# Block 2's attention keys and values as two split units, and a new order of the units around them

**Profiler page.** One profiled execution on the slowest core, in us unless ns is written; L12 is line 12 of the kernel. 1 busy time (PEld: TensorE's weight loads), 2 busy tenths in 40 slices (PEclk: granted clock), 3 DMA queues, 4 the chain that ended last, 5 costly groups with the idle time before them and its releaser, 6 DMA issues. The chain is left out here.

```text
span 2252.1 us, 33220 instructions
## 1 busy us (share of the span) xinstructions
PE 2138.9 (95%) x13056; PEld 1891.8 (84%) x13056; DVE 827.3 (37%) x1843; ACT 1057.2 (47%) x2036; POOL 1601.2 (71%) x1279
## 2 busy tenths in 40 slices
PE   5999999996889999999999999999999999999998
PEld 5888899795878899898677888998887787889996
DVE  3332465066531466072312173331242220553321
ACT  2344566453244566444452375544444522665443
POOL 5396798892377688988794507898897854348887
PEclk9899999997999999999999899999999999999999
DMA  5644355542034376445345413555443445215553
GB/s 208 136 177 150 114 188 186 202 168 75 1 113 174 125 240 210 169 159 187 137 163 174 150 39 113 187 188 184 171 174 129 168 152 187 75 47 179 187 187 122
DMA packets 217703, 343.17 MB, mean 152 GB/s; under 512 B 8618, under 2 KB 124426, under 8 KB 217420
## 3 DMA queue, kind: packets, MB, share of 16 engines
q1 hardware_dynamic: 205552, 331.21, 42.6%
q10 hardware_dynamic: 11995, 9.84, 2.2%
HBM read 336.83 MB, written 4.19 MB: 151 GB/s over the span
## 5 line engine op out<-in xcount | busy, mean ns | idle before, releaser
L1339 POOL TENSOR_TENSOR w_lo<-ring,w_hi 128x512 fp32r<-128x512 f32 x1184 | 1541.4, 1318 | 540.6 <-ACT w_hi L1445 486.1
L1445 ACT ACTIVATE w_hi<-ring 128x512 fp32r<-128x512 f32 x1184 | 742.2, 632 | 871.4 <-PE bank L699 353.2
L699 PE MATMUL bank<-x_hi,w_hi 128*128 128x256 f32 x2080 | 595.2, 286 | 14.7 <-POOL w_lo L1339 7.7
L702 PE MATMUL bank<-x_lo,w_hi 128*128 128x256 f32 x2080 | 592.2, 285 | 0.0
L703 PE MATMUL bank<-x_hi,w_lo 128*128 128x256 f32 x2080 | 591.9, 285 | 0.0
L699 PEld LDWEIGHTS bank<-x_hi,w_hi 128*128 128x128 f32 x2080 | 403.0, 194 | 18.3 <-DVE E L2336 7.3
L702 PEld LDWEIGHTS bank<-x_lo,w_hi 128*128 128x128 f32 x2080 | 403.1, 194 | 0.2
L703 PEld LDWEIGHTS bank<-x_hi,w_lo 128*128 128x128 f32 x2080 | 402.9, 194 | 0.0
L724 PE MATMUL bank<-w_hi,x_hi 128*128 128x512 f32 x720 | 291.3, 405 | 16.2 <-POOL w_lo L1339 12.8
L728 PE MATMUL bank<-w_hi,x_lo 128*128 128x512 f32 x720 | 283.4, 394 | 0.0
L727 PE MATMUL bank<-w_lo,x_hi 128*128 128x512 f32 x720 | 283.3, 393 | 0.0
(11 more groups left out here) (313 smaller groups left out, 2396.7 us busy)
## 6 DMA issues: line engine op xcount, KB each, us to landing
ring<-in_w_in SPq DMA_DIRECT2D x72, 1024.0 KB, 6.6
ring<-in_ffn_w_up SPq DMA_DIRECT2D x44, 1024.0 KB, 7.7
ring<-in_w_ffn_in SPq DMA_DIRECT2D x44, 1024.0 KB, 6.8
ring<-in_ffn_w_down SPq DMA_DIRECT2D x20, 1024.0 KB, 6.0
ring<-in_w_ffn_out SPq DMA_DIRECT2D x20, 1024.0 KB, 6.3
ring<-in_xattn_wkv SPq DMA_DIRECT2D x16, 1024.0 KB, 6.3
ring<-in_w_o_ret SPq DMA_DIRECT2D x16, 1024.0 KB, 6.0
ring<-in_od_w_in SPq DMA_DIRECT2D x12, 1024.0 KB, 7.2
```

The source lines that it names most:

```text
L699: m = mm(out_, view(w_hi)[:, k, :], x_hi[:, 4 * kh + k, :], start=start, stop=False)
L702: mm(out_, view(w_hi)[:, k, :], x_lo[:, 4 * kh + k, :], start=False, stop=False)
L1339: tt(view(w_lo), src, view(w_hi), ALU.subtract).then_inc(w_lo_ready, 1)
L1445: return A(o, i_, ACT.Copy, **kw)
```

**Starting point.**

- time, median of 3 runs: 2253.94 us (2252.58 to 2255.69)
- the profiled execution: 2253.9 us, span 2252.1 us
- mean granted clock of TensorE: 0.975
- PE busy: 2138.9 us (95%)
- ACT busy: 1057.2 us (47%)
- POOL busy: 1601.2 us (71%)
- DVE busy: 827.3 us (37%)

**Reference program.**

```python
h = rms_norm(x, norm_mix_g[i])
proj = h @ w_in[i]
q_r, k_r, v_r, g_r, q_n, kv_n, gate_n, m_a, m_b = jnp.split(proj, cuts, axis=-1)
...                                    # retention
y_ret = (jax.nn.silu(g_r) * o_r) @ w_o_ret[i]
kv = kv_n.reshape(B, T, 6, NSA_KV_GROUPS, NSA_HD)      # 6 * 2 * 64 = 768 channels
o_n = nsa(q_n.reshape(B, T, NSA_HEADS, NSA_HD),
          kv[:, :, 0], kv[:, :, 1], kv[:, :, 2], kv[:, :, 3], kv[:, :, 4], kv[:, :, 5],
          jax.nn.sigmoid(gate_n).reshape(B, T, NSA_HEADS, 3),
          cmp_pos_k[i], cmp_pos_v[i], cmp_w1_k[i], cmp_w2_k[i], cmp_w1_v[i], cmp_w2_v[i], rel_bias)
y_nsa = o_n.astype(x.dtype) @ w_o_nsa[i]
mixed = (jax.nn.sigmoid(m_a) * y_ret + jax.nn.sigmoid(m_b) * y_nsa) @ w_out[i]
```

**Change tried.** The three key and value units become two split units. `kk` holds the 512 channels that are wanted channel-major (k_c, v_c, k_s, k_w), `vv` the 304 that are wanted token-major (v_s, v_w and the gates); its pieces are 304 wide. The order becomes `kk`, `qn0`, `cmp_k`, `vv`, `cmp_v`, `qn1`, `mb0`, `mb1`. The turning of the hidden units and the compressed keys and values are computed inside `qn1`, the compressed scores inside `mb0`. The zeros of the attention's buffers are written by VectorE, not GpSimd, and block 2 no longer makes `xnT`.

```diff
@@ -60,6 +60,7 @@
 HELD = 4
 
 
+VALUES = 304
 Q_R, K_R, V_R, G_R, Q_N, KV_N, GATE_N, M_A, M_B = 0, 1024, 2048, 4096, 6144, 7168, 7936, 7984, 9008
 
 
@@ -482,14 +483,23 @@
                 cols(units, f"{L}ma{j}", w, M_A + j * 512, 512)
             for j in range(4):
                 rows(units, f"{L}oret{j}", I["w_o_ret_2"][i], j * 512, 4)
-            cols(units, f"{L}kv_a", w, KV_N, 384)
-            cols(units, f"{L}kv_b", w, KV_N + 384, 128)
-            cols(units, f"{L}kv_c", w, KV_N + 512, 304)
-            for j, n in enumerate("kv"):
+            def compression(n):
                 v = lambda s: ring[:, s, :].rearrange("p (k n) -> p k n", k=16)
                 src = I[f"cmp_w1_{n}_2"][i].rearrange("(k p) n -> p k n", p=P)
                 unit(units, f"{L}cmp_{n}", [(lambda s, a=a, v=v: v(s)[:, a:a + 8, :], src[:, a:a + 8, :]) for a in (0, 8)])
-                cols(units, f"{L}qn{j}", w, Q_N + j * 512, 512)
+
+            def two_ranges(name, width, *ranges):
+
+                v = lambda s: ring[:, s, 0:KT * width].rearrange("p (k n) -> p k n", k=KT)
+                unit(units, name, [(lambda s, o=o, n=n: v(s)[:, :, o:o + n], w[:, c:c + n].rearrange("(k p) n -> p k n", p=P))
+                                   for o, c, n in ranges])
+
+            two_ranges(f"{L}kk", 512, (0, KV_N, 384), (384, KV_N + 512, 128))
+            cols(units, f"{L}qn0", w, Q_N, 512)
+            compression("k")
+            two_ranges(f"{L}vv", VALUES, (0, KV_N + 384, 128), (128, KV_N + 640, 176))
+            compression("v")
+            cols(units, f"{L}qn1", w, Q_N + 512, 512)
             for j in range(2):
                 cols(units, f"{L}mb{j}", w, M_B + j * 512, 512)
             for j in range(2):
@@ -502,12 +512,14 @@
 
 
         BY_CHANNELS = {f"{L}up{j}" for L in range(4) for j in range(FF_UNITS)} | {"eq", "ek", "odq", "odk", "odv"} \
-            | {f"{L}{n}{j}" for L in (2, 3) for n in ("qr", "kr", "qn") for j in range(2)} \
+            | {f"{L}{n}{j}" for L in (2, 3) for n in ("qr", "kr", "qn") for j in range(2)} | {"2kk", "3kk"} \
             | {f"{L}{n}{j}" for L in (0, 1) for n in ("xq", "xkv") for j in range(2)}
         BY_TOKENS = {"ev", "ep", "ozu", "ozv", "odg"} | {f"{L}{n}{j}" for L in (0, 1) for n in ("mix", "xo") for j in range(2)} \
             | {f"{L}xkv{j}" for L in (0, 1) for j in (2, 3)} | {f"{L}{n}{j}" for L in (2, 3) for n in ("vr", "gr") for j in range(4)} \
             | {f"{L}{n}{j}" for L in (2, 3) for n in ("ma", "mb", "onsa", "out") for j in range(2)}
         BY_ROWS = {f"{L}down{j}" for L in range(4) for j in range(DOWN_UNITS)} | {f"{L}oret{j}" for L in (2, 3) for j in range(4)}
+        NARROW = {"2vv", "3vv"}
+        BY_TOKENS |= NARROW
         SPLIT = BY_CHANNELS | BY_TOKENS | BY_ROWS
         AFTER_NORM = {"eq"} | {f"{L}up0" for L in range(4)} | {"2qr0", "3qr0"}
         FIRST_ROWS = {f"{L}down0" for L in range(4)} | {f"{L}oret0" for L in (2, 3)}
@@ -556,6 +568,8 @@
                 k, n = row_part(name, p)
                 p0 = 2 * k + n
                 return ring[:, s, p0 * PIECE:(p0 + 1) * PIECE], held
+            if name in NARROW:
+                return ring[:, s, p * VALUES:(p + 1) * VALUES], lambda v: v[:, p % HELD, 0:VALUES]
             return ring[:, s, p * PIECE:(p + 1) * PIECE], held
 
         RMS = ["0m", "mem", "0x", "0f", "1m", "1x", "1f", "leave", "2m", "2f", "3m", "3f", "out"]
@@ -706,6 +720,7 @@
 
             def split_token_major(name, x_hi, x_lo, key=None, second_half=None, after=None, made=None):
                 b0 = 2 * (index[name] % 2)
+                n = VALUES if name in NARROW else PIECE
                 for t in range(TT):
                     B.take(pe, (name, "t", t), b0 + t)
                 for k in range(KT):
@@ -721,11 +736,12 @@
                     view = piece_of(name, 0, k)[1]
                     for t in range(TT):
                         hi, lo = x_hi[:, k, t * P:(t + 1) * P], x_lo[:, k, t * P:(t + 1) * P]
-                        m = mm(bank[b0 + t][:, :], hi, view(w_hi), start=k == 0, stop=False)
+                        acc = bank[b0 + t][:, 0:n]
+                        m = mm(acc, hi, view(w_hi), start=k == 0, stop=False)
                         if t == 0:
                             m.then_inc(piece_started, 1)
-                        mm(bank[b0 + t][:, :], hi, view(w_lo), start=False, stop=False)
-                        m = mm(bank[b0 + t][:, :], lo, view(w_hi), start=False, stop=k == KT - 1)
+                        mm(acc, hi, view(w_lo), start=False, stop=False)
+                        m = mm(acc, lo, view(w_hi), start=False, stop=k == KT - 1)
                         if k == KT - 1:
                             m.then_inc(full[b0 + t], 1)
 
@@ -1180,57 +1196,65 @@
                     for t in range(TT):
                         B.wait_emptied(pe, ("rT", L, u, t))
                 rows_projection(f"{L}oret", 4, rt_hi, rt_lo, 16, ready)
-                pe.wait_ge(xn_ready, 2 + i)
-                channel_major(f"{L}kv_a", xnT, tiles=3, width=384)
-                token_major(f"{L}kv_b", xnT, n=P, width=P)
-                channel_major(f"{L}kv_c", xnT, tiles=1, width=304, finish=False)
-                token_major(f"{L}kv_c", xnT, c0=P, n=176, width=304, banks=(4, 5))
-
-                pe.wait_ge(*ND.after("x", i))
-                for j, n in enumerate("kv"):
-                    s, _ = unit_at(f"{L}cmp_{n}")
+                channel_major(f"{L}kk", x_parts)
+                channel_major(f"{L}qn0", x_parts)
+
+                def hidden_units(j):
+
+                    if j == 0:
+                        pe.wait_ge(*ND.after("x", i))
+                    s, _ = unit_at(f"{L}cmp_{'kv'[j]}")
                     B.take(pe, ("hid", L, j), 6)
                     for lp in range(16):
                         m = mm(bank[6][0:2 * N_CMP, 0:256], n_x[j][:, lp, :], ring[:, s, lp * 256:(lp + 1) * 256],
                                start=lp == 0, stop=lp == 15)
                     m.then_inc(full[6], 1)
                     unit_done()
-                    if j == 0:
-                        channel_major(f"{L}qn0", x_parts)
-                for j in range(2):
-                    B.wait_emptied(pe, ("hid", L, j))
-                B.take(pe, ("hidT", L), 7)
-                for j in range(2):
+
+                def turn_hidden():
+
+                    for j in range(2):
+                        B.wait_emptied(pe, ("hid", L, j))
+                    B.take(pe, ("hidT", L), 7)
+                    for j in range(2):
+                        for c in range(2):
+                            m = tr(bank[7][:, (2 * j + c) * 30:(2 * j + c + 1) * 30], n_hid[j][:, c * P:(c + 1) * P], ident[0:30, 0:30])
+                    m.then_inc(full[7], 1)
+
+                def compressed():
+
+                    B.wait_emptied(pe, ("hidT", L))
+                    pe.wait_ge(layer_loads, i * 32 + 32)
+                    B.take(pe, ("kc", L), 4)
                     for c in range(2):
-                        m = tr(bank[7][:, (2 * j + c) * 30:(2 * j + c + 1) * 30], n_hid[j][:, c * P:(c + 1) * P], ident[0:30, 0:30])
-                m.then_inc(full[7], 1)
-                B.wait_emptied(pe, ("hidT", L))
-                pe.wait_ge(layer_loads, i * 32 + 32)
-                B.take(pe, ("kc", L), 4)
-                for c in range(2):
-                    m = mm(bank[4][0:NSA_HD, 0:30], n_w2[:, 0, c, :], n_hT[:, 0, c, :], start=c == 0, stop=c == 1)
-                m.then_inc(full[4], 1)
-                B.take(pe, ("vc", L), 5)
-                for g in range(2):
-                    for c in range(2):
-                        m = mm(bank[5][0:N_CMP, g * NSA_HD:(g + 1) * NSA_HD], n_hT[:, 1, c, g * N_CMP:(g + 1) * N_CMP], n_w2[:, 1, c, :],
-                               start=c == 0, stop=c == 1)
-                m.then_inc(full[5], 1)
-                channel_major(f"{L}qn1", x_parts)
-
-                B.wait_emptied(pe, ("kc", L))
-                for j in range(2):
-                    for q in range(2):
-                        B.wait_emptied(pe, (f"{L}qn{j}", q))
-                B.take(pe, ("cs", L), 6)
-                for t in range(TT):
-                    for a in range(NSA_HEADS):
-                        m = mm(bank[6][:, (t * NSA_HEADS + a) * N_CMP:(t * NSA_HEADS + a + 1) * N_CMP],
-                               n_qT[:, a // 2, t * P:(t + 1) * P], n_kc[:, 2 * (a // 8) + a % 2, 0:N_CMP], start=True, stop=True)
-                m.then_inc(full[6], 1)
-
-                for j in range(2):
-                    token_major(f"{L}mb{j}", x_parts)
+                        m = mm(bank[4][0:NSA_HD, 0:30], n_w2[:, 0, c, :], n_hT[:, 0, c, :], start=c == 0, stop=c == 1)
+                    m.then_inc(full[4], 1)
+                    B.take(pe, ("vc", L), 5)
+                    for g in range(2):
+                        for c in range(2):
```

(135 more changed lines are left out.)

**Effect.** About level: a run takes 0.47% less time than it did.

| | before | after |
|---|---|---|
| time, median of 6 runs each | 2254.38 us (2252.58 to 2255.69) | 2242.78 us (2240.11 to 2245.40) |
| ratio, 95% interval | | 0.9953 (0.9942 to 0.9963) |
| the profiled execution, its span | 2253.9 us, 2252.1 us | 2240.45 us, 2238.5 us |
| PE, POOL busy | 2138.9, 1601.2 us | 2129.1, 1624.9 us |

The kernel became 11.6 us faster by the medians, 0.5%. The same stage after the change, in windows: the channel-major keys with the first query unit, the first compression, the token-major values, the second compression with the wait behind it, the second query unit, the start of the first gate unit with the scores in it, and the rest of the gate units. The columns are those of the earlier trace rows.

The account below looks back on a forecast made before the run. TensorE, busy 95% of the span, was taken as the bound. A gain of 7.5 us per layer, 15 for both, less about 1.5 us for the bank flip, gave 13.5 us: 2240.5 us, within 2233 to 2248.

Parts of the forecast that it names:

- The keys and values: Key and value stage of each layer: split products, 11.4 us channel-major plus 7 us token-major, gaining 6.5 us per layer.
- The waits: TensorE idle in each layer's key, value and compression stage: 4 of 4.3 us go, about 1 plus 2 us come.
- The old 4.3 us: TensorE idle at the first compression with its query-weight wait (2.4 us) and two later stretches (1.9 us); 4 should go.
- the two forecast new waits: Per layer: second compression's weights about 1 us late; first gate piece perhaps 2 us, as ScalarE empties compressed keys and values first.
- The small score products: Small score matmuls, at clock 0.59, moved into a gate unit: their price stays the same.
- The bank flip: First layer's output projection opens banks the last attention head still uses, after one unit fewer: about 1.5 us lost.
- The zeros of the attention's buffers on VectorE: Zeros, 5.6 us on GpSimd, go to VectorE, with over 10 us of room before the compression's input: no cost.
- The strongest way to be slower: GpSimd (32 more subtractions) and two-slot ring fall behind; six units per layer wait some 2 us: near 2262 us; slower 0.03.

**Why the prediction was right in its time, and what was wrong inside it.**

The forecast was 13.5 us gained, to 2240.5 us; measured were 11.6 us, to 2242.78 us.

**The main cause** of the 11.6 us gained is the kind of product of the keys and values. With the new units and the new order kept, and only these products whole float32 again, the kernel took 2253.67 us, as the kernel before (2253.41 us beside it, ratio 1.0003). The products alone are about 3.9 us per layer of this in the trace (14.0 us for 11.65 and 8.4 us for 7.1, and a gap of 0.3); the rest of what comes back is a longer wait ahead of the second query unit and small score products that ran longer at TensorE's half clock of 1.2 GHz (mean clock 0.72 and 0.61 in the two layers). The new order and the new units alone gained nothing net. A plain product with one 128 x 128 weight tile and 256 columns took 10.5 us / 24 = 0.44 us, the three split ones together 11.65 us / 32 = 0.36 us, a ratio of 1.20. The Trainium skill's page "FP8 and Floating Point Precision", section "TensorE Precision Notes", says that true float32 needs four passes through the array. The trace agrees in the direction only: if each of the three split products were one pass, four to three would be 1.33, and 1.20 was measured.

**The keys and values, forecast to fall from 24.9 to 18.4 us per layer: right in kind, 0.7 us too low.** They take 11.65 + 7.1 us, and a gap of 0.35 us: 19.1 us. Of the 5.8 us gained there, 4.0 us are the products (22.8 us for 18.8), and the rest is mainly a wait of 1.6 us for weights that is gone. The second layer's gain is larger, from 25.7 to 19.1 us, because that wait was 2.4 us there. The forecast took its 24.8 us for that layer from a wrong window: it began at 1853.9 us, and the stage begins at 1833.6 us. The right window of the kernel before reads

```profile
1833.60:1859.30 25.70, 22.80 (x130) 20.39 (x129) 11.43 (x29) 2.56 (x8) 5.62 (x8) 1.00 0.45 136
```

The two numbers are close by chance.

**The waits, forecast to shrink by 1 us net per layer (4 us go, 3 us come): wrong.** The old 4.3 us outside the key and value window did go, and the two forecast new waits came at their size (1.3 us for the second compression's weights, 1.7 us ahead of the gate unit). But a third came, for the banks of the token-major values, 2.2 and 3.4 us, so that the waits grew by about 1 us in the first layer and 1.6 us in the second. The forecast followed weights and remainders and did not ask which banks the second query unit opens. With ScalarE emptying these banks before it rounds the next weights, the wait fell to 0.5 and 1.9 us, and the kernel took 2233.43 us; 5.6 us of this gain lie in the two layers' stages in the trace, the rest elsewhere and unexplained. The wait cost more than its length: behind it the second query unit of the first layer began at nearly half clock,

```profile
1242.60:1247.20 4.60, 4.60 (x25) 4.38 (x26) 0.00 (x0) 3.35 (x7) 2.26 (x3) 0.63 1.04 398
```

and its window of 16.5 us had a mean clock of 0.90; without the wait it had 1.00 and took 15.0 us. A wait of this length does not always bring that. In the kernel before, the first query unit stood behind a wait of 2.5 us in the first layer and of 2.7 us in the second; only the second brought the slower clock, and with it 13.2 us for 11.8:

```profile
1229.60:1241.40 11.80, 11.76 (x97) 11.66 (x98) 0.69 (x1) 4.31 (x7) 8.66 (x7) 1.00 0.63 209
1869.00:1882.30 13.30, 13.22 (x97) 13.12 (x98) 0.69 (x1) 4.35 (x7) 8.78 (x7) 0.87 0.59 195
```

**The small score products, forecast to keep their price inside the gate unit: wrong, to the kernel's gain.** In the kernel before they took 11.8 and 11.1 us, mostly at half clock; inside the gate unit 8.5 and 8.4 us, with the gate's own work unchanged. The second layer before and after:

```profile
1904.30:1915.40 11.10, 11.10 (x65) 11.10 (x66) 0.00 (x0) 0.00 (x0) 0.00 (x0) 0.63 0.24 92
...
1896.80:1905.10 8.30, 8.30 (x66) 8.30 (x64) 0.00 (x0) 0.00 (x0) 1.91 (x2) 0.84 0.00 0
```

That is about 3 us per layer, and it hid the missed wait in the total. Put back ahead of the gate unit, they took 11.4 and 9.8 us and the kernel 2247.03 us, 4.3 us more, of which the trace shows only some 2 us in the two stages. Why the clock falls later is not settled: in the kernel with whole float32 keys and values the scores took 11.4 us in one layer although they lay inside the gate unit.

**The bank flip, forecast at 1.5 us lost once: the wait is right, the loss is half of it.** One unit fewer swaps the pairs of banks for the units that follow. The first layer's output projection now waits for the last head's banks, where it waited for a remainder before; the lines of the kernel before and of the changed one:

```profile
PE bank L724 <- POOL w_lo L1339: 0.9, 1, 0.9
...
PE bank L740 <- DVE x_lo L1913: 1.6, 1, 1.6
```

So 0.7 us were lost.

**The zeros of the attention's buffers on VectorE, forecast to be free with over 10 us of room: free, but with 2 us of room.** The compression's input was ready at 1215.3 us and TensorE began it at 1217.4 us. The forecast did not allow for VectorE's old work slowing down beside GpSimd, which now makes remainders at that time. Four of VectorE's products from 1190 to 1225 us, in the kernel before, in the changed one, and with the zeros written by GpSimd again, so that these products ran beside zeros and not beside remainders:

```profile
L2384 DVE TENSOR_TENSOR region<-region,E 128x512 f32<-128x512 f32 x4 | 2.6, 688 | 52.6 <-ACT region L1529 52.6
...
L2407 DVE TENSOR_TENSOR region<-region,E 128x512 f32<-128x512 f32 x4 | 6.2, 1612 | 0.0
...
L2411 DVE TENSOR_TENSOR region<-region,E 128x512 f32<-128x512 f32 x4 | 2.6, 689 | 53.1 <-ACT region L1551 53.1
```

That the zeros could not stay at their place on GpSimd once the keys were split is shown by that last kernel: TensorE waited 7.2 us per layer, and the kernel took 2258.96 us.

**The strongest way to be slower**, GpSimd and the two-slot ring of weights falling behind at each of six units per layer, did not come. The 32 more remainders (16 wide and 16 narrow; GpSimd busy 1624.9 for 1601.2 us) are made mostly while TensorE works; only three units per layer waited. The price given for this case was a little low too: twelve waits of 2 us on top of the forecast make about 2264 us, where it said 2262. So the forecast of 13.5 us gained came near the 11.6 us measured partly by luck: two errors of about 3 us per layer nearly cancel, waits and half clock missed on one side, cheaper scores on the other.

**What to carry to other kernels.**

When units are reordered, list for each not only when its weights arrive but which banks it opens and what the emptying engine does just before: an engine that works in program order and waits for a late transfer holds every bank behind it, here for 2.2 and 3.4 us. When a plain float32 product is turned into three split ones, the price moves to the engines that prepare the pieces, so whatever stands ahead of the first piece on them, here 5.6 us of zeros on GpSimd, has to go elsewhere in the same change. Short idle times of TensorE are to be priced with the slower clock that can follow: it came behind the wait of 2.2 us here, 1.5 us on top, and not behind one of 2.5 us in the kernel before.

**What was not expected of the hardware.**

VectorE slows down when GpSimd works beside it, but only where both of its tensor operands lie in SBUF. Groups of VectorE from 1190 to 1225 us of the changed kernel (line 2407 multiplies two SBUF tiles, line 2418 a PSUM bank and an SBUF tile):

```profile
L2407 DVE TENSOR_TENSOR region<-region,E 128x512 f32<-128x512 f32 x4 | 6.2, 1612 | 0.0
L2418 DVE TENSOR_TENSOR E<-bank,R_b 64x120 f32<-64x120 f32 x16 | 5.1, 358 | 0.2
```

and the same two of the kernel before, where GpSimd wrote zeros or stood idle:

```profile
L2396 DVE TENSOR_TENSOR E<-bank,R_b 64x120 f32<-64x120 f32 x16 | 4.9, 348 | 4.7 <-PE bank L774 4.6
...
L2384 DVE TENSOR_TENSOR region<-region,E 128x512 f32<-128x512 f32 x4 | 2.6, 688 | 52.6 <-ACT region L1529 52.6
```

The first went from 688 to 1612 ns, the second from 348 to 358 ns. GpSimd pays too: its remainders took 1463 ns in the mean from 1196 to 1215 us and 1298 ns from 1230 to 1240 us of the kernel before. The Trainium skill's page "GPSIMD Engine Reference", section "Specifications", says that GpSimd shares its SBUF interfaces with VectorE and contends with VectorE instructions of two SBUF inputs; the trace agrees.

TensorE's half clock makes equal code unequal: in the six profiled executions retention's output in the first layer, ahead of everything that the edits moved on TensorE, ended between 1190.8 and 1196.3 us. Differences of 2 or 3 us between single profiles were therefore read from the stages, not from the spans.
